# First conditioning in four groups, with three blocks of the first projection multiplied in between

## The chip, the cores and the metric

The kernel runs on one core of a Trainium2 chip. The core has five engines with an instruction stream each: TensorE (PE, matrix multiplication into PSUM), VectorE (DVE), ScalarE (ACT), GpSimd (POOL) and SyncE (SP, which only issues DMAs here). They are ordered against each other by semaphores alone. The metric is the device time of one execution in microseconds (us). The kernel before took 1631.94 us (median of 3 runs, 1627.99 to 1637.01).

## The reference, cut to what matters

The program is one step of a diffusion trunk of two layers: a state-space mixer (SSD), a feed-forward block, a gated-delta mixer (GDN) and a feed-forward block. There are 384 tokens (128 of context and 256 latents) of 1024 channels. The change touches only how it begins: shift and scale of the first sub-layer are computed from the conditioning vector, x is modulated with them, and the result goes through the first projection.

```python
def adaln_params(cond, w_ada, b_ada):
    ada = (jax.nn.silu(cond) @ w_ada + b_ada)[:, None, :]
    return tuple(jnp.split(ada, 6, axis=-1))

def modulate(x, shift, scale):
    return x * (1.0 + scale) + shift

def ssd_mixer(h, ...):
    proj = h @ w_in          # h = modulate(x, shift, scale), 1024 -> 6208 channels
    ...
```

Context and latents have a conditioning vector each, so a shift or a scale is two columns wide.

## The kernel before, in words

Channels lie on the 128 partitions: `xr` holds x as 8 tiles of 128 channels by 384 tokens. Weights come from HBM in blocks of 128 output channels by 1024 input channels (512 KB each) into a ring `raw` of four slots; SP issues the next load when the block that was in its slot has been used up. 16 such blocks of `w_ada` give the first shift (blocks 0 to 7) and scale (8 to 15), 49 blocks of `w_in` the first projection. TensorE multiplies `w_ada` blocks in full precision straight from the ring (`ada_block`, 8 instructions of which the hardware makes 16 records, semaphore `ada_used`); all 16 accumulate in PSUM bank 5, ScalarE copies the rows out (`ada_rows`), one matmul turns them into columns (`ada_columns`), VectorE adds the bias and adds 1 to the scale (`ada_ready`).

The projections are done in two halves per operand. A weight block is rounded by ScalarE (`whi`, `split_hi`), and GpSimd subtracts that from the block (`wlo`, `split_one_lo`); both have two slots. The input is split likewise: ScalarE writes the modulated and rounded `hhi`, VectorE the modulated x at full precision (`hmod`) and the rest `hlo` (`modulate_hi`, `modulate_lo`). Each of the 8 input tiles k then takes three matmuls of 384 columns (`whi` with `hhi`, `whi` with `hlo`, `wlo` with `hhi`), so that a block is 24 matmuls (lines 998 to 1000, `sin_pe`). Block 0 waits for each tile of the input in turn (`h_ready`), and holds the time-step rows; from block 1 on ScalarE and VectorE take each finished block out of PSUM through a short convolution.

The order is written out by hand on each engine. At other places of the kernel the first three blocks of a projection are prepared ahead of their input in a buffer of their own (`head_w`, `HEAD = 3`) and multiplied together, tile by tile, by `multiply_head`; the first projection does not use it before.

## Time and profile before

| | |
|---|---|
| median of 3 runs | 1631.94 us |
| lowest, highest | 1627.99, 1637.01 us |
| the profiled execution | 1631.33 us |
| its span, first to last instruction | 1629.2 us |
| instructions in it | 30876 |
| DMA traffic | 209.63 MB |

The rows further down come from that one profiled execution. Its start times are in us from the span's start. A matmul's record gives when it began and how long it took; records of matmuls that follow each other overlap, so their pace is the distance of their starts. An engine's idle time stands in brackets behind a row, with what ended it.

### The profile page before, as it was taken

Reading aid. Unit: us, or ns where it says so; the run is one execution under the profiler, and the core shown is the slowest. Engines: PE = TensorE matmul, PEld = TensorE weight load, DVE = VectorE, ACT = ScalarE, POOL = GpSimd, SP = SyncE. Lnnn points to the kernel's source line nnn. Section 1 sums busy time; section 2 is a strip of 40 time slices with the busy share of each in tenths; the row PEclk is TensorE's granted clock in tenths of the full one; section 3 lists DMA queues with packets and bytes.
Section 4 is the critical chain, followed back from the end, with each engine's and each line's share of the span. In section 5 each row is a group of like instructions: output and inputs, shape, how many; then the busy total and the mean of one; then the engine's idle time right before and its main releaser. Section 6 shows DMA issues by size and latency. Waiting matters only on the chain.

```text
span 1629.2 us, 30876 instructions
## 1 busy us (share of the span) xinstructions
PE 1540.5 (95%) x11703; PEld 1464.4 (90%) x11703; DVE 873.0 (54%) x1811; ACT 789.6 (48%) x1426; POOL 903.9 (55%) x516
## 2 busy tenths in 40 slices
PE   4999998999999999999999999999988999999996
PEld 2899997888898999999999989788778989999996
DVE  0633202777436777712573449498873247777323
ACT  1654435777335544423676663554543344544333
POOL 0455555677572555657255556777753644555552
PEclk9999999999999999999999999899979999999998
DMA  9334446887551444434134323101124433444430
GB/s 332 103 117 130 126 123 211 301 296 269 177 157 52 129 124 121 152 120 154 52 91 156 104 91 104 40 27 40 40 45 138 140 94 104 129 125 129 138 125 39
DMA packets 57729, 209.63 MB, mean 129 GB/s; under 512 B 6288, under 2 KB 6416, under 8 KB 57232
## 3 DMA queue, kind: packets, MB, share of 16 engines
q1 hardware_dynamic: 56464, 205.96, 39.1%
q10 hardware_dynamic: 1152, 2.10, 0.3%
q8 instruction: 79, 1.29, 0.3%
q14 instruction: 34, 0.28, 0.0%
HBM read 200.63 MB, written 7.41 MB: 128 GB/s over the span
## 4 chain that ended last, share of the span: by engine, by line
PE 77%; issue 10%; POOL 5%; DVE 4%; ACT 3%; DMA 1%; POOLq 0%; DVEq 0%; SPq 0%; ACTq 0%
PE ps L755 6%; PE ps L757 6%; PE ps L756 6%; PE ps L663 6%; PE ps L664 6%; PE ps L665 6%; PE ps L998 4%; PE ps L1000 4%; PE ps L999 4%; PE ps L2699 3%; PE ps L2701 3%; PE ps L2700 3%; POOL wlo L318 3%; PE ps L388 2%; PE ps L1803 2%
## 5 line engine op out<-in xcount | busy, mean ns | idle before, releaser
L318 POOL TENSOR_TENSOR wlo<-raw,whi 128x1024 fp32r<-128x1024 f32 (+1 forms) x195 | 494.3, 2535 | 447.4 <-ACT whi L306 447.1
L306 ACT ACTIVATE whi<-raw 128x1024 fp32r<-128x1024 f32 (+1 forms) x241 | 265.7, 1103 | 523.1 <-PE ps L665 188.9
L755 PE MATMUL ps<-hhi,whi 128*128 128x384 f32 x656 | 219.8, 335 | 2.4 <-POOL wlo L318 1.9
L829 DVE SCALAR_TENSOR_TENSOR evac<-ps,vec,evac 128x189 f32<-128x189 f32 (+3 forms) x440 | 166.5, 412 | 99.6 <-ACT evac L770 70.0
L757 PE MATMUL ps<-hhi,wlo 128*128 128x384 f32 x656 | 219.2, 334 | 0.0
L756 PE MATMUL ps<-hlo,whi 128*128 128x384 f32 x656 | 219.1, 334 | 0.0
L2464 POOL TENSOR_TENSOR wlo<-raw,whi 128x1024 fp32r<-128x1024 f32 x46 | 111.2, 2417 | 124.3 <-ACT whi L306 124.3
L998 PE MATMUL ps<-hhi,whi 128*128 128x384 f32 x392 | 133.3, 340 | 10.6 <-DVE hlo L450 9.9
L999 PE MATMUL ps<-hlo,whi 128*128 128x384 f32 x392 | 132.0, 337 | 0.0
L1000 PE MATMUL ps<-hhi,wlo 128*128 128x384 f32 x392 | 131.9, 337 | 0.0
L2699 PE MATMUL ps<-hhi,whi 128*128 128x384 f32 x368 | 126.5, 344 | 0.7 <-POOL wlo L2464 0.7
L755 PEld LDWEIGHTS ps<-hhi,whi 128*128 128x128 f32 x656 | 123.1, 188 | 4.3 <-issue 3.2
L2701 PE MATMUL ps<-hhi,wlo 128*128 128x384 f32 x368 | 123.6, 336 | 0.0
L2700 PE MATMUL ps<-hlo,whi 128*128 128x384 f32 x368 | 123.5, 336 | 0.0
L756 PEld LDWEIGHTS ps<-hlo,whi 128*128 128x128 f32 x656 | 123.1, 188 | 0.0
L757 PEld LDWEIGHTS ps<-hhi,wlo 128*128 128x128 f32 x656 | 123.1, 188 | 0.0
L723 DVE SCALAR_TENSOR_TENSOR xr<-ps,ada,xr 128x128 f32<-128x128 f32 x64 | 23.8, 413 | 183.1 <-PE ps L665 183.0
L663 PE MATMUL ps<-ghi,whi 128*128 128x384 f32 x352 | 118.6, 337 | 1.3 <-POOL wlo L318 1.3
L665 PE MATMUL ps<-ghi,wlo 128*128 128x384 f32 x352 | 117.6, 334 | 0.0
L664 PE MATMUL ps<-glo,whi 128*128 128x384 f32 x352 | 117.6, 334 | 0.0
L663 PE MATMUL ps<-yhi,whi 128*128 128x384 f32 x256 | 88.5, 346 | 4.2 <-POOL wlo L318 4.2
L664 PE MATMUL ps<-ylo,whi 128*128 128x384 f32 x256 | 86.9, 340 | 0.0
(350 smaller groups left out, 3507.7 us busy)
## 6 DMA issues: line engine op xcount, KB each, us to landing
raw<-w_in_in SPq DMA_DIRECT2D x98, 512.0 KB, 3.5
raw<-w_ada_in SPq DMA_DIRECT2D x96, 512.0 KB, 4.5
raw<-w_up_in SPq DMA_DIRECT2D x88, 512.0 KB, 3.5
raw<-w_down_in SPq DMA_DIRECT2D x32, 704.0 KB, 4.1
raw<-w_out_in SPq DMA_DIRECT2D x32, 512.0 KB, 3.5
qe<-e_keep SPq DMA_DIRECT2D x8, 512.0 KB, 6.9
s<-s_ssd_in SPq DMA_DIRECT2D x8, 256.0 KB, 4.5
o_ssd_out<-st_sb ACTq DMA_DIRECT2D x8, 256.0 KB, 2.2
```

The lines of the kernel that those rows point to most:

```text
L306: act.activation(whi[:, z.mod(SPL), 0:p.kt * P], raw[:, b.mod(RAW), 0:p.kt * P], ACT.Copy).then_inc(hi_ready, 1)
L318: pool.tensor_tensor(wlo[:, z.mod(SPL), 0:p.kt * P], raw[:, b.mod(RAW), 0:p.kt * P], whi[:, z.mod(SPL), 0:p.kt * P].bitcast(F32), ALU.subt ...
L663: pe.matmul(out, a, rhi[:, h, :], start=(r == 0), stop=False)
L664: pe.matmul(out, a, rlo[:, l, :], start=False, stop=False)
L665: mm = pe.matmul(out, b, rhi[:, h, :], start=False, stop=(r == 2 * p.kt - 1))
L755: pe.matmul(out, a, hhi[:, k, :], start=(k == 0), stop=False)
L756: pe.matmul(out, a, hlo[:, k, :], start=False, stop=False)
L757: mm = pe.matmul(out, b, hhi[:, k, :], start=False, stop=(k == DT - 1))
L998: pe.matmul(out, a, hhi[:, k, :], start=(k == 0), stop=False)
L999: pe.matmul(out, a, hlo[:, k, :], start=False, stop=False)
L1000: mm = pe.matmul(out, b, hhi[:, k, :], start=False, stop=(k == DT - 1))
L2699: pe.matmul(out, a, hhi[:, k, :], start=(k == 0), stop=False)
```

## The change

The 16 `w_ada` blocks are taken in four groups of four: group g has the two shift blocks and the two scale blocks of input tiles 2g and 2g+1. Each group has a PSUM bank of its own (5 or 6), its own copy of rows by ScalarE, its own turning matmul, and two small VectorE instructions for bias and 1 + scale. ScalarE and VectorE modulate two tiles of x after each group; the full-precision product goes to PSUM banks 2, 3 and 7 and no longer to `hmod` in SBUF. Blocks 0 to 2 of the first projection are loaded in the ring behind the second group, split into `head_w` by ScalarE and GpSimd, and multiplied by `multiply_head` in three pieces: tiles 0 and 1 ahead of group 2, tiles 2 to 5 ahead of group 3, tiles 6 and 7 after it. x is loaded behind the first four `w_ada` blocks; the masks and the constant for GDN are loaded later, and ScalarE's copy of the latter moves from the start to step 11 of the projection.

```diff
+            if name == "ada_first":
+                for j in range(HEAD):
+                    taken[8 + j] = ("head", j + 1)
+                raw_n += HEAD
...
-        def multiply_head(pe, n, banks):
-
-            pe.wait_ge(head_lo, HEAD * (n + 1))
+        def multiply_head(pe, n, banks, lo=0, hi=DT):
+
+            pe.wait_ge(head_lo, HEAD * (n + 2))
             w_hi, w_lo = head_w
-            for k in range(DT):
+            for k in range(lo, hi):
...
-        def ada_first_pe(pe):
+        def start_pe(pe):
+            def blocks(g):
+                bank = 5 + g % 2
+                if g > 1:
+                    pe.wait_ge(ada_ready, 2 * g - 2)
+                for a in range(4):
+                    ada_block(pe, Idx(4 * g + a + HEAD * (g // 2)), bank, a, 4)
+                pe.wait_ge(ada_row, g + 1)
+                ada_columns(pe, 4, bank)
+
             pe.wait_ge(cond_silu, 1)
-            for j in range(ADA_1):
-                ada_block(pe, Idx(j), 5, j, ADA_1)
-            pe.wait_ge(ada_row, 1)
-            ada_columns(pe, ADA_1, 5)
+            blocks(0)
+            blocks(1)
+            multiply_head(pe, -1, (4, 0, 1), 0, 2)
+            blocks(2)
+            multiply_head(pe, -1, (4, 0, 1), 2, 6)
+            blocks(3)
+            multiply_head(pe, -1, (4, 0, 1), 6, 8)
...
+        def start_act(act):
+            for g in range(4):
+                act.wait_ge(ada_used, 4 * g + 4)
+                if g:
+                    act.wait_ge(ada_tr, g)
+                ada_rows(act, 5 + g % 2, 4)
+                act.wait_ge(ada_ready, 2 * g + 2)
+                act.wait_ge(x_in, 16)
+                for t in (2 * g, 2 * g + 1):
+                    for a, b, c in SEQS:
+                        i = act.activation(hhi[:, t, a:b], xr[:, t, a:b], ACT.Identity, bias=ada[:, 0, t, c:c + 1],
+                                           scale=ada[:, 0, DT + t, c:c + 1])
+                    i.then_inc(h_hi, 1)
+                if g == 1:
+                    for k in range(HEAD):
+                        head_split_hi(act, "ada_first", k)
+            for k in range(2):
+                split_hi(act, phase["ssd_in"], Idx(HEAD + k))
...
+                dve.tensor_tensor(out[0], columns[0], bias[0], ALU.add).then_inc(ada_ready, 1)
+                dve.scalar_tensor_tensor(out[1], columns[1], 1.0, bias[1], ALU.add, ALU.add).then_inc(ada_ready, 1)
...
+                        i = dve.tensor_scalar(whole(t)[:, a:b], xr[:, t, a:b], ada[:, 0, DT + t, c:c + 1],
+                                              ada[:, 0, t, c:c + 1], ALU.mult, ALU.add)
...
             for s in range(N_IN):
                 t = s - 1
-                if s + 2 < N_IN:
+                if s == 3:
+                    split_hi(act, sin, Idx(HEAD + 3))
+                if HEAD + 4 <= s + 2 < N_IN:
                     split_hi(act, sin, Idx(s + 2))
                 if 0 <= t < CONV_T:
                     conv_centre(t)
+                if s == 2:
+                    split_hi(act, sin, Idx(HEAD + 2))
...
-                block(s, t % 4 if s else 4)
+                if s >= HEAD:
+                    block(s, t % 4)
...
-            load_first(sp, phase["ada_first"])
-            sp.dma_start(masks[:], io["masks"]).then_inc(masks_in, 16)
-            load_rest(sp, phase["ada_first"])
+            start_loads(sp, 0)
             sp.dma_start(xr[:], io["x"]).then_inc(x_in, 16)
-            load_first(sp, phase["ssd_in"])
...
+            start_loads(sp, 1)
+            for j in range(HEAD):
+                load_at(sp, phase["ssd_in"], j, 8 + j)
+            start_loads(sp, 2)
+            start_loads(sp, 3)
```

The new instructions stand like this. SP, at the program's start, before (`raw` is the ring, `xr` is x):

```order
L2809 DMA vec<-vec_in 128x945
L278 DMA raw<-w_ada_in 128x1024 x4
L2811 DMA masks<-masks_in 128x768
...
L278 ISA [waits ada_used]
L278 DMA raw<-w_ada_in 128x1024
...
L2813 DMA xr<-x_in 128x3072
L278 DMA raw<-w_in_in 128x1024 [waits ada_used] x4
```

SP at the same place, after:

```order
L2849 DMA vec<-vec_in 128x945
L273 DMA raw<-w_ada_in 128x1024 x4
L2851 DMA xr<-x_in 128x3072
L273 DMA raw<-w_ada_in 128x1024 [waits ada_used] x4
L273 DMA raw<-w_in_in 128x1024 [waits ada_used] x3
L273 DMA raw<-w_ada_in 128x1024 [waits ada_used]
L273 DMA raw<-w_ada_in 128x1024 [waits head_lo] x3
L273 DMA raw<-w_ada_in 128x1024 [waits ada_used] x4
```

x is now ahead of the second group, three projection blocks are ahead of the third, and three loads of the third group wait for GpSimd's head splits (`head_lo`).

TensorE between the last `w_ada` block and the first projection, before:

```order
L388 MATMUL ps<-raw,scond 32x128 [waits raw_in3]
L388 MATMUL ps<-raw,scond 32x128 x7
L395 MATMUL ps<-vec,arow 128x32 [waits ada_row]
L998 MATMUL ps<-hhi,whi 128x384 [waits masks_in,h_lo,h_hi,lo_ready]
L999 MATMUL ps<-hlo,whi 128x384
L1000 MATMUL ps<-hhi,wlo 128x384
```

TensorE after the second group, after:

```order
L402 MATMUL ps<-vec,arow 128x8 [waits ada_row]
L358 MATMUL ps<-hhi,head_hi 128x384 [waits h_hi,head_lo]
L359 MATMUL ps<-hhi,head_lo 128x384
...
L362 MATMUL ps<-hlo,head_hi 128x384 [waits h_lo]
...
L395 MATMUL ps<-raw,scond 32x128 [waits raw_in3,ada_ready]
L395 MATMUL ps<-raw,scond 32x128 x7
```

The head matmuls now stand between the conditioning groups, and the first of them waits for all three blocks in `head_lo`, so that the third group waits behind it.

ScalarE from the copy of the rows, before:

```order
L415 ACTIVATE arow<-ps 128x128 [waits ada_used]
L306 ACTIVATE whi<-raw 128x1024 [waits blk_done,raw_in0]
L306 ACTIVATE whi<-raw 128x1024 [waits blk_done,raw_in1]
L436 ACTIVATE hhi<-xr,ada 128x128 [waits x_in,ada_ready]
L436 ACTIVATE hhi<-xr,ada 128x256
```

ScalarE in the second and third group, after:

```order
L441 ACTIVATE arow<-ps 128x128 [waits ada_tr,ada_used]
L456 ACTIVATE hhi<-xr,ada 128x128 [waits x_in,ada_ready]
L456 ACTIVATE hhi<-xr,ada 128x256
L456 ACTIVATE hhi<-xr,ada 128x128
L456 ACTIVATE hhi<-xr,ada 128x256
L335 ACTIVATE head_hi<-raw 128x1024 [waits raw_in0]
L335 ACTIVATE head_hi<-raw 128x1024 [waits raw_in1]
L335 ACTIVATE head_hi<-raw 128x1024 [waits raw_in2]
```

The weight splits that stood ahead of the modulation now stand behind the modulation of tiles 2 and 3.

## Rows read from the trace of the kernel before

**Rows 1.** The page: busy time by engine, and the chain by engine.
```profile
PE 1540.5 (95%) x11703; PEld 1464.4 (90%) x11703; DVE 873.0 (54%) x1811; ACT 789.6 (48%) x1426; POOL 903.9 (55%) x516
...
PE 77%; issue 10%; POOL 5%; DVE 4%; ACT 3%; DMA 1%; POOLq 0%; DVEq 0%; SPq 0%; ACTq 0%
```
**Rows 2.** Busy time by stretch: engines, granted clock, DMA share, GB/s.
```profile
0.00:31.20 31.20, 17.30 (x256) 9.56 (x256) 0.47 (x1) 1.50 (x2) 0.20 (x4) 1.00 0.92 332
31.20:39.80 8.60, 0.64 (x3) 0.54 (x3) 1.78 (x6) 4.11 (x8) 2.92 (x2) 1.00 0.89 362
39.80:50.50 10.70, 8.29 (x24) 5.82 (x25) 9.88 (x21) 6.24 (x14) 2.08 (x1) 1.00 0.33 99
```
**Rows 3.** Timeline, loads and conditioning matmuls: start, us, engine, line, [idle before].
```profile
3.20 0.45 SPq L2811 DMA_DIRECT2D masks<-masks_in  x1
...
10.31 1.08 PE L388 MATMUL ps<-raw,scond 128*32 128x128 f32 x16 [0.18 <-DMA raw<-w_ada_in]
12.58 1.08 PE L388 MATMUL ps<-raw,scond 128*32 128x128 f32 x16 [1.19 <-DMA raw<-w_ada_in]
...
13.83 1.08 PE L388 MATMUL ps<-raw,scond 128*32 128x128 f32 x16 [0.17 <-DMA raw<-w_ada_in]
...
24.77 0.34 SPq L2813 DMA_DIRECT2D xr<-x_in  x1
...
30.11 1.08 PE L388 MATMUL ps<-raw,scond 128*32 128x128 f32 x16 [0.59 <-DMA raw<-w_ada_in]
```
**Rows 4.** Timeline, from the last conditioning block to the modulation.
```profile
31.26 0.28 ACT L415 ACTIVATE arow<-ps 128x128 f32<-128x128 f32 x1 [27.08 <-PE ps L388]
...
32.57 0.17 DVE L405 TENSOR_SCALAR ada<-ada 128x16 f32<-128x16 f32 x1
34.57 0.67 DVE L445 TENSOR_SCALAR hmod<-xr,ada 128x128 f32<-128x128 f32 x2 [1.83 <-DMA xr<-x_in]
```
**Rows 5.** Timeline, first weight splits and the modulation.
```profile
36.88 4.99 POOL L318 TENSOR_TENSOR wlo<-raw,whi 128x1024 fp32r<-128x1024 f32 x2 [36.43 <-ACT whi L306]
...
37.98 7.11 ACT L436 ACTIVATE hhi<-xr,ada 128x128 fp32r<-128x128 f32 x16
...
39.57 2.71 DVE L445 TENSOR_SCALAR hmod<-xr,ada 128x128 f32<-128x128 f32 x2
...
42.79 0.66 DVE L445 TENSOR_SCALAR hmod<-xr,ada 128x128 f32<-128x128 f32 x2
...
43.97 0.66 DVE L445 TENSOR_SCALAR hmod<-xr,ada 128x128 f32<-128x128 f32 x2
```
**Rows 6.** Timeline of TensorE, matmuls of the first projection.
```profile
40.25 0.52 PE L999 MATMUL ps<-hlo,whi 128*128 128x384 f32 x1
...
40.57 0.52 PE L1000 MATMUL ps<-hhi,wlo 128*128 128x384 f32 x1
...
50.66 0.35 PE L998 MATMUL ps<-hhi,whi 128*128 128x384 f32 x1
...
59.00 0.33 PE L998 MATMUL ps<-hhi,whi 128*128 128x384 f32 x1
...
68.12 0.41 PE L998 MATMUL ps<-hhi,whi 128*128 128x384 f32 x1 [0.63 <-POOL wlo L318]
```
**Rows 7.** TensorE by stretch: busy time, granted clock, DMA share, GB/s.
```profile
260.00:262.00 2.00, 2.00 (x33) 0.52 0.80 304
```
**Rows 8.** Timeline of TensorE over the same stretch and around it.
```profile
259.72 0.61 PE L1283 MATMUL ps<-masks,proj 128*128 128x128 f32 x3 [2.30 <-DVE gm_s L1414]
...
260.68 1.94 PE L388 MATMUL ps<-raw,scond 128*32 128x128 f32 x32
...
263.68 1.08 PE L388 MATMUL ps<-raw,scond 128*32 128x128 f32 x32
```
**Rows 9.** Timeline of ScalarE, step 12 of the first projection.
```profile
105.86 1.06 ACT L306 ACTIVATE whi<-raw 128x1024 fp32r<-128x1024 f32 x1 [4.94 <-PE ps L1000]
```
**Rows 10.** The page: weight loads, KB each, us to landing.
```profile
raw<-w_in_in SPq DMA_DIRECT2D x98, 512.0 KB, 3.5
```

More of the change, by code:

```diff
@@ new lines, in start_pe @@
+        def start_pe(pe):
[3 more added lines that the diff above has]
+                    pe.wait_ge(ada_ready, 2 * g - 2)
+                for a in range(4):
+                    ada_block(pe, Idx(4 * g + a + HEAD * (g // 2)), bank, a, 4)
+                pe.wait_ge(ada_row, g + 1)
+                ada_columns(pe, 4, bank)
+            pe.wait_ge(cond_silu, 1)
+            blocks(0)
[5 more added lines that the diff above has]
+            multiply_head(pe, -1, (4, 0, 1), 6, 8)
@@ new lines, in start_dve, with whole @@
+        def start_dve(dve):
+            def whole(t):
+                return ps[:, (2, 3, 7)[t % 3], 0:TOK]
+            for g in range(4):
+                bank = 5 + g % 2
+                columns = [ps[:, bank, 4 * q:4 * q + 4].rearrange("p (n c) -> p n c", c=2) for q in range(2)]
+                first = (2 * g, 8 + 2 * g)
+                bias = [v("b_ada")[:, n:n + 2].unsqueeze(2).to_broadcast([P, 2, 2]) for n in first]
+                out = [ada_flat[:, n:n + 2, :] for n in first]
+                dve.wait_ge(ada_tr, g + 1)
+                dve.tensor_tensor(out[0], columns[0], bias[0], ALU.add).then_inc(ada_ready, 1)
+                dve.scalar_tensor_tensor(out[1], columns[1], 1.0, bias[1], ALU.add, ALU.add).then_inc(ada_ready, 1)
+                dve.wait_ge(ada_ready, 2 * g + 2)
+                dve.wait_ge(x_in, 16)
+                for t in (2 * g, 2 * g + 1):
+                    if t >= 3:
+                        dve.wait_ge(h_lo, t - 2)
+                    for a, b, c in SEQS:
+                        i = dve.tensor_scalar(whole(t)[:, a:b], xr[:, t, a:b], ada[:, 0, DT + t, c:c + 1],
+                                              ada[:, 0, t, c:c + 1], ALU.mult, ALU.add)
+                    i.then_inc(h_mod, 1)
+                    dve.wait_ge(h_mod, t + 1)
+                    dve.wait_ge(h_hi, t + 1)
+                    dve.tensor_tensor(hlo[:, t, :], whole(t), hhi[:, t, :].bitcast(F32), ALU.subtract).then_inc(h_lo, 1)
@@ L2838, in _ @@
                 if lay == 0:
-                    split_lo(pool, phase["ssd_in"])
+                    for j in range(HEAD):
+                        head_split_lo(pool, "ada_first", j)
+                    split_lo(pool, phase["ssd_in"], HEAD)
                     ssd_pool(pool)
```

96 lines of the change are left out of this document (34 added, 62 removed).

## The prediction, made before the changed kernel ran

> **What bounds the kernel now.** I read the busy times and the chain by engine first, then the timeline of the first 70 us, because the change touches nothing behind them but the numbers that semaphores are waited for and the place of one copy. TensorE is busy for 95% of the span and makes up 77% of the chain [rows 1]: what the change can move is how long the rest of the kernel, which is TensorE's, is kept from starting. The stretches show the start in three parts [rows 2]. Up to 31.2 us TensorE is busy for 17.3 us with conditioning blocks and waits for loads at a DMA share of 0.92. From 31.2 to 39.8 it has 0.64 us of work. From 39.8 to 50.5 it does 24 matmuls, block 0 of the first projection, at the pace of the modulation. Blocks 1 and 2 follow without a break, and block 3 starts at 59.00 [rows 6]. That time is my mark: from block 3 on both kernels do the same work in TensorE, so the difference is that of block 3's start, and of the stalls close behind it.
>
> 48 matmuls from 50.66 to 59.00 make 0.174 us each at the 2.4 GHz level; the pair at 40.25 and 40.57 is 0.32 apart, the 1.2 GHz level [rows 6]. By that pace block 5 should start at 67.3, and it starts at 68.12, released by GpSimd's split [rows 6]: a stall of 0.8 us.
>
> **The change, step by step.** Times are those of the profiled execution.
>
> *Loads up to the second group.* The fourth conditioning block starts at 10.31; blocks that follow each other in the queue are 1.25 us apart (12.58 and 13.83), and the 2.27 from 10.31 to 12.58 has the 384 KB of masks in it [rows 3]. In their place now stand the 1536 KB of x, three blocks' worth: 3.8 us. So x lands at 14.1, and the second group's blocks at 15.4, 16.6, 17.9 and 19.1; the last is used up 1.08 later, at 20.2. If x takes as long as it did before, from 30.11 to 34.57 [rows 3, 4], it is 0.7 later. The first group is modulated in the meantime.
>
> *From used blocks to columns.* The last old block ends at 31.19; the scale is ready at 32.74 [rows 3, 4]: 1.55 us. The new chain has the same four steps on fewer columns, so the second group's columns are ready at 21.8.
>
> *Modulation and head splits.* 16 instructions of ScalarE take 7.11 [rows 5], so two tiles (4 instructions) take 1.8: 23.6. Only then come the three head splits. ScalarE's takes 1.06 [rows 9] and GpSimd's 2.5 (two in 4.99) [rows 5], one behind the other: 23.6 + 1.1 + 3 x 2.5 = 32.2. TensorE's first head matmul waits for the third of them. It therefore idles from about 21.5 to 32.2, longer than the idle time that the change is to fill. This is the step that decides the forecast.
>
> *TensorE from there to block 3.* The work is 72 head matmuls and 8 conditioning blocks. A matmul costs 0.174 or 0.32 as above; a conditioning block 1.08 at the lower level [rows 3] and 0.54 at the upper (two in 1.08) [rows 8].
> - First 18 matmuls, after a long idle time: lower level, 5.8, to 38.0.
> - Third group: three of its loads wait for the three GpSimd splits (27.2, 29.7, 32.2) and land 3.5 us later [rows 10], the last at 35.7, so they are in time. Four blocks between 2.2 and 4.3 us; I take 3.2, to 41.2, and 1.0 for rows and turning: 42.2.
> - 36 matmuls, 6.3 at the upper and 11.5 at the lower level; I take 7.7, since TensorE has been busy since 32.2: 49.9. The fourth group's loads follow the third group's blocks from 39 us on, 3.5 for the first and 1.25 for each after it, the last by about 46.5: in time.
> - Fourth group: 2.2, to 52.1; its columns 1.55 later, at 53.7.
> - VectorE does a tile in 1.17 us (42.79 to 43.97) [rows 5], so `hlo` of tile 7 is there at 56.0 and the head blocks end at about 56.8.
> - Block 3's own split waits in ScalarE behind the last modulation: 53.7 + 1.8 + 1.1, then 2.5 on GpSimd: 59.1. TensorE idles from 56.8 to 59.1.
>
> So block 3 starts at 59.1 instead of 59.00. The work of three blocks is done early, but it now stands in a chain with the groups it was put between: two column chains, and one more split, come one after the other where before there were one chain and no split.
>
> *Clock behind the gap.* After an idle time of 2.30 us before 259.72 the granted clock is 0.52 [rows 7, 8]: 32 conditioning records take 1.94 instead of 1.08, and the upper level is back by 263.68 [rows 8]. That is some 3.4 us at half speed, worth 1.7 us. The gap before block 3 has that size, so I charge 1.7; the bounds are 0 (the gap comes out shorter) and 2.5.
>
> *Stall at block 5.* In the new order the table loads of ScalarE fall partly into the wait for block 3. The 0.8 goes; ScalarE's later steps leave about 0.4 at block 7 (between 0 and 1).
>
> *Moved and small edits.* The constant's copy (a 128x1024 copy, 1.06) moves to step 11, behind which ScalarE idles 4.94 us [rows 9]: free; without that cover it would be 1.06. Before, one VectorE pair for tile 1 took 2.71 instead of 0.66 while GpSimd split block 1 [rows 5]; that stall goes, and it is part of the 59.00 of before, not a further gain. Masks and constant are loaded later, where loads leave room.
>
> VectorE's product now goes to PSUM. Bounds: no change, or 0.3 us on each of the last two tiles, from the 0.66 of a pair, as half of it would be slower by as much again [rows 5]. I take nothing; the range holds 0.6. The Trainium skill (VectorE: DVE Perf Modes, section Mode 2×_2P) says that a one-source instruction is doubled in pace only between SBUF operands; by that rule the last columns' path to `hlo` would grow by about 0.4, estimated from its one element per cycle at 0.96 GHz. No row here shows the case.
>
> *Sum.* +0.1 (block 3) + 1.7 (clock) - 0.8 + 0.4 (stalls) = +1.4 us. The profiled execution took 1631.33, 2.1 above its span and 0.6 below the median; so 1632.7, which is 0.8 above the median of the runs shown.
>
> **Rivals.**
> - *The clock stays up.* If the upper level came at once at 32.2 and held, the pieces are 3.1 (to 35.7 with the wait for the last load), 2.2, 1.0, 6.3, 2.2, 1.55, 1.8, 1.1 and 2.5: block 3 at 54.4, with no loss at the gap and no stall: -5.4, 1625.9. For it: the row at 263.68, full pace amid small work. Against it: the first matmuls after the 7.6 us idle before 39.8 ran at the lower level, 0.32 apart.
> - *The clock stays down (slower).* Place: the second stretch of 36 head matmuls and the conditioning blocks at its sides. At 0.32 throughout it costs 3.8 more, the fourth group 2.1, the third 1.1: +7.0, 1639.7. It decides once the lower level lasts over more than about half of those 36; then the whole is slower by 0.3% or more. For it: conditioning blocks ran at 1.08 all through the first 31 us though TensorE was busy for 17.3 of them [rows 2, 3], so they did not raise the clock. Against it: in block 0, matmuls of this kind did. The Trainium skill (TensorE: Matmul & The Clock Gate, Part 1) has the half clock as the default, which activity releases and idleness brings back; the trace agrees with both halves (0.52 after 2.30 us idle) [rows 7, 8]. By that rule each wait that the new order adds is a chance to fall back, and this rival is what it would make of many.
> - *The splits are not what TensorE waits for.* If x and the second group landed together and early, or the splits ran beside the modulation, the heads would start up to 3 us sooner: 1629.7. Against it: in each engine's order the splits stand behind the modulation of tiles 2 and 3.
>
> **How the numbers follow.** Chances: forecast 0.60, with its own range of 1629.5 to 1636; clock up 0.13; clock down 0.14; earlier splits 0.13. The time is the forecast's, 1632.7. The range goes to just inside the first two rivals, 1625.5 to 1639. Two medians of this kernel can be told apart from about 0.5%, 8 us, since three runs spread over 9. No case gives a gain of that size; only the spread of runs with the clock up could: 0.07. A loss of it needs the clock down and a little more: 0.09. Within: 0.84.
>
> **What would show it.** In the new trace: x landing near 14 us; the second group's last block used near 20; three GpSimd splits end to end, ending near 32; the first head matmul right behind the third of them, at 0.32 pace; block 3 near 59, released by GpSimd, with a gap over 2 us before it and a granted clock near 0.5 behind it. The forecast is wrong if head matmuls start before 30 us, if the 36 run mostly at one level (which of the two says which rival), or if the difference arises anywhere behind 75 us.

## The result: faster by 0.3%, block 3 starts 5.0 us earlier

The changed kernel took 1627.01 us (median of 20 executions, 1623.88 to 1634.43), the kernel before 1632.0 us (20 executions, 1627.63 to 1639.8). The ratio is 0.997, with a 95% interval of 0.9959 to 0.9981. The forecast was 1632.7 us, 0.8 us above the kernel before, and its likeliest case was a small loss. The time lies inside the range, but it moved the other way: the change gains about 5 us (3 to 7 by the interval), nearest to the first rival, "The clock stays up" (1625.9 us).

The mark of the prediction, the start of block 3, shows it. Before it was 59.00 [rows 6], now it is 53.97. The page says nothing of it: engine sums and chain by engine of the changed kernel have TensorE at 95% of the span and 78% of the chain, 95% and 77% before [rows 1].

Here is the new start in the timeline of the changed kernel (start, duration, engine, line; idle time ahead of it in brackets), from x to block 3. L456 is ScalarE's modulation, L335 and L340 are the head splits, L358 the first of the head matmuls, L395 conditioning blocks, L402 the turning matmul, L1036 the first matmul of a projection block.

```profile
14.21 1.86 ACT L456 ACTIVATE hhi<-xr,ada 128x128 fp32r<-128x128 f32 x4 [2.33 <-DMA xr<-x_in]
...
19.23 1.08 PE L395 MATMUL ps<-raw,scond 128*32 128x128 f32 x16 [0.15 <-DMA raw<-w_ada_in]
...
21.61 1.86 ACT L456 ACTIVATE hhi<-xr,ada 128x128 fp32r<-128x128 f32 x4 [0.95 <-DVE ada L477]
...
23.38 2.93 ACT L335 ACTIVATE head_hi<-raw 128x1024 fp32r<-128x1024 f32 x3
24.50 6.94 POOL L340 TENSOR_TENSOR head_lo<-raw,head_hi 128x1024 fp32r<-128x1024 f32 x3 [24.04 <-ACT head_hi L335]
31.49 0.69 PE L358 MATMUL ps<-hhi,head_hi 128*128 128x384 f32 x1 [10.18 <-POOL head_lo L340]
...
34.86 0.44 PE L359 MATMUL ps<-hhi,head_lo 128*128 128x384 f32 x1
35.14 0.34 PE L358 MATMUL ps<-hhi,head_hi 128*128 128x384 f32 x1
...
36.46 1.95 PE L395 MATMUL ps<-raw,scond 128*32 128x128 f32 x64
...
39.06 0.43 PE L358 MATMUL ps<-hhi,head_hi 128*128 128x384 f32 x1
...
45.52 1.96 PE L395 MATMUL ps<-raw,scond 128*32 128x128 f32 x64
...
48.56 1.86 ACT L456 ACTIVATE hhi<-xr,ada 128x128 fp32r<-128x128 f32 x4 [0.74 <-DVE ada L477]
...
49.69 0.41 PE L358 MATMUL ps<-hhi,head_hi 128*128 128x384 f32 x1 [1.43 <-ACT hhi L456]
...
51.45 5.05 POOL L322 TENSOR_TENSOR wlo<-raw,whi 128x1024 fp32r<-128x1024 f32 x2 [20.01 <-ACT whi L310]
...
53.97 0.41 PE L1036 MATMUL ps<-hhi,whi 128*128 128x384 f32 x1 [0.89 <-POOL wlo L322]
54.22 0.34 PE L1037 MATMUL ps<-hlo,whi 128*128 128x384 f32 x1
```

Read it from the top. x is there at 14.2, the second group's last block is used at 20.31 (19.23 and 1.08), its columns are ready at about 21.6. Three splits of GpSimd stand end to end and finish at 31.44; the first head matmul follows and TensorE has waited 10.18 us for it. Up to here it is the chain that was predicted. Then comes what was not: the pace is 0.32 us a matmul for only 3.6 us. From 35.1 on the records last 0.34 instead of 0.52, and from there TensorE is at its upper level up to block 3 and beyond, through the two groups of conditioning blocks (64 records in 1.95) and through the waits of 1.43 and 0.89 us.

The profiled execution of the changed kernel was the slowest of its 20 (1634.43 us, span 1632.6), so its end cannot be set against that of before; the milestones can. Block 3 starts 5.0 us earlier; the first projection's last matmuls start at 251.3 instead of 254.8; the GDN projection's last at 1030.9 instead of 1032.3, and the second out-projection's last at 1327.6 instead of 1324.0. What is lost between the last two is far behind anything that the change touches; run e11 below repeats the kernel and does not show it.

### The profile page after: what moved, and what is told of

The parts are those of the page before. It is cut to its first block, busy times and chain, and to the rows that moved or that the text cites. A ratio compares the mean times of both kernels' runs of the same rounds, so it can differ in the third digit from the quotient of the medians.

```text
span 1632.6 us, 30687 instructions
## 1 busy us (share of the span) xinstructions
PE 1543.7 (95%) x11709; PEld 1471.4 (90%) x11709; DVE 875.7 (54%) x1817; ACT 790.8 (48%) x1429; POOL 905.0 (55%) x516
## 4 chain that ended last, share of the span: by engine, by line
PE 78%; issue 8%; ACT 4%; POOL 4%; DVE 4%; DMA 2%; SPq 0%; POOLq 0%; DVEq 0%; ACTq 0%
PE ps L790 6%; PE ps L792 6%; PE ps L791 6%; PE ps L698 6%; PE ps L700 6%; PE ps L699 6%; PE ps L1036 4%; PE ps L1037 4%; PE ps L1038 4%; PE ps L2739 3%; PE ps L2741 3%; PE ps L2740 3%; POOL wlo L322 3%; PE ps L395 2%; PE ps L1843 2%
## 5 line engine op out<-in xcount | busy, mean ns | idle before, releaser
L322 POOL TENSOR_TENSOR wlo<-raw,whi 128x1024 fp32r<-128x1024 f32 (+1 forms) x192 | 487.1, 2538 | 421.3 <-ACT whi L310 421.2
L790 PE MATMUL ps<-hhi,whi 128*128 128x384 f32 x656 | 219.8, 335 | 2.5 <-POOL wlo L322 2.0
L792 PE MATMUL ps<-hhi,wlo 128*128 128x384 f32 x656 | 219.2, 334 | 0.0
L791 PE MATMUL ps<-hlo,whi 128*128 128x384 f32 x656 | 219.1, 334 | 0.0
L2739 PE MATMUL ps<-hhi,whi 128*128 128x384 f32 x368 | 127.2, 346 | 0.7 <-POOL wlo L2504 0.7
L1036 PE MATMUL ps<-hhi,whi 128*128 128x384 f32 x368 | 123.9, 337 | 1.1 <-POOL wlo L322 0.9
L2741 PE MATMUL ps<-hhi,wlo 128*128 128x384 f32 x368 | 124.3, 338 | 0.0
L2740 PE MATMUL ps<-hlo,whi 128*128 128x384 f32 x368 | 124.0, 337 | 0.0
L1038 PE MATMUL ps<-hhi,wlo 128*128 128x384 f32 x368 | 123.7, 336 | 0.0
L1037 PE MATMUL ps<-hlo,whi 128*128 128x384 f32 x368 | 123.7, 336 | 0.0
L700 PE MATMUL ps<-yhi,wlo 128*128 128x384 f32 x256 | 87.0, 340 | 0.0
```

Of the source, the lines that this page charges most:

```text
L322: pool.tensor_tensor(wlo[:, z.mod(SPL), 0:p.kt * P], raw[:, b.mod(RAW), 0:p.kt * P], whi[:, z.mod(SPL), 0:p.kt * P].bitcast(F32), ALU.subt ...
L700: mm = pe.matmul(out, b, rhi[:, h, :], start=False, stop=(r == 2 * p.kt - 1))
L790: pe.matmul(out, a, hhi[:, k, :], start=(k == 0), stop=False)
L791: pe.matmul(out, a, hlo[:, k, :], start=False, stop=False)
L792: mm = pe.matmul(out, b, hhi[:, k, :], start=False, stop=(k == DT - 1))
L1036: pe.matmul(out, a, hhi[:, k, :], start=(k == 0), stop=False)
```

## The experiments

All times are set against the kernel before on the same chip. "Mark" is the start of block 3, the 73rd matmul of the first projection (three blocks of 24 come before it). "From the fourth block" is the mark less the start of the fourth conditioning block, up to which all kernels issue the same loads.

| run | what it is | mark, us | mark from the fourth block, us | median, us | ratio (95%) |
|---|---|---|---|---|---|
| before | | 59.00 | 48.69 | 1632.0 | 1 |
| changed | | 53.97 | 43.52 | 1627.01 | 0.997 (0.9959 to 0.9981) |
| e1 | before, x loaded early | 61.35 | 50.52 | 1634.24 | 1.0007 (0.9991 to 1.0024) |
| e2 | e1 with the product in PSUM | 59.16 | 48.70 | 1630.85 | 0.9993 (0.9976 to 1.001) |
| e3 | changed, VectorE splits the heads | 50.84 | 40.44 | 1626.0 | 0.9955 (0.9935 to 0.9975) |
| e4 | changed, heads behind all groups | 57.29 | 46.23 | 1628.05 | 0.9975 (0.9955 to 0.9994) |
| e5 | changed, 26 unused matmuls in the wait | 53.23 | 42.46 | 1624.07 | 0.9945 (0.9926 to 0.9964) |
| e6 | changed, wait ahead of block 3 longer | 56.42 | 45.68 | 1631.42 (one) | |
| e7 | changed, heads loaded one group earlier | 54.22 | 44.05 | 1627.31 | 0.9974 (0.9954 to 0.9995) |
| e8 | e7 with VectorE's splits | 51.42 | 40.63 | 1624.25 | 0.9942 (0.9923 to 0.9962) |
| e9 | e3 with unused matmuls in three waits | 50.48 | 39.65 | 1622.99 | 0.9942 (0.9925 to 0.996) |
| e10 | changed, wait of 5 us ahead of block 3 | 59.92 | 49.30 | 1625.58 (one) | |
| e11 | changed, once more | 53.51 | 43.57 | 1624.0 (one) | |
| e12 | e9 without one of the three fillings | 50.75 | 40.05 | 1622.19 | 0.993 (0.9905 to 0.9955) |

Intervals are about 0.2% to each side, some 3 us. So differences between kernels of a us or two are read from the mark, and single times (e6, e10, e11) from nothing but their traces: executions of one kernel spread over 10 us and more. A mark is one execution too. The fourth conditioning block starts at 10.31 before and between 9.94 and 11.06 in the others, ahead of anything that an edit touches. The two profiles of the changed kernel show what that does: their marks are 53.97 and 53.51, but 43.52 and 43.57 from the fourth block. Where 0.5 us matters, the fourth column is the one to read.

### e1 and e2: the order of the loads, and the product in PSUM

```diff
             load_first(sp, phase["ada_first"])
-            sp.dma_start(masks[:], io["masks"]).then_inc(masks_in, 16)
-            load_rest(sp, phase["ada_first"])
             sp.dma_start(xr[:], io["x"]).then_inc(x_in, 16)
+            load_rest(sp, phase["ada_first"])
+            sp.dma_start(masks[:], io["masks"]).then_inc(masks_in, 16)
```

> The kernel before with one edit: x is loaded behind the first four conditioning blocks instead of behind all sixteen, and the masks behind the sixteen. Theory A (the gain of 5 us comes from TensorE doing head matmuls between conditioning groups; the order of the loads is only part of it): conditioning ends some 2.5 us later, but the projection's first block is in the ring sooner, so the first projection matmul moves from 39.8 to about 37.5 and the time by -2 to -2.5 us. Theory B (the order of the loads is the whole gain, since x no longer stands between the last conditioning block and the first weight block): block 3 of the projection starts near 54 and the time falls by 5.

Measured: ratio 1.0007. Theory A's gain of 2.5 us did not come, and Theory B's of 5 is refuted. x takes the queue's time wherever it stands: the last conditioning block starts at 33.99 instead of 30.11 [rows 3], 3.9 us later, and the first matmul of block 0 at 42.17 instead of 39.79. The idle time ahead of the modulation (1.83 us for x, [rows 4]) went, but behind the copy of the rows ScalarE waits 2.71 us for the first weight block. By itself loading x early gains nothing here.

e2 adds the other half that the groups need, VectorE's product in PSUM:

```diff
-                    i = dve.tensor_scalar(hmod[:, t, a:b], xr[:, t, a:b], ada[:, 0, DT + t, c:c + 1],
+                    i = dve.tensor_scalar(whole(t)[:, a:b], xr[:, t, a:b], ada[:, 0, DT + t, c:c + 1],
...
-                dve.tensor_tensor(hlo[:, t, :], hmod[:, t, :], hhi[:, t, :].bitcast(F32), ALU.subtract).then_inc(h_lo, 1)
+                dve.tensor_tensor(hlo[:, t, :], whole(t), hhi[:, t, :].bitcast(F32), ALU.subtract).then_inc(h_lo, 1)
```

> As e1, and VectorE's product goes to PSUM, as in the changed kernel. Theory A: the pair that took 2.71 us beside GpSimd's split takes under 1 us, but each of the 8 tiles takes 1.36 instead of 1.17 (0.86 + 0.56 in the changed kernel's trace); net -0.5 us over e1, so -2.5 to -3 against before. Theory B: -5 or more against before.

Measured: ratio 0.9993, mark 59.16 against e1's 61.35. Neither theory's gain came. The 2.2 us between the two marks are not the work of PSUM. TensorE's timeline of e1, then of e2:

```profile
33.99 1.08 PE L388 MATMUL ps<-raw,scond 128*32 128x128 f32 x16 [1.48 <-DMA raw<-w_ada_in]
...
42.17 0.66 PE L998 MATMUL ps<-hhi,whi 128*128 128x384 f32 x1 [6.07 <-DVE hlo L450]
```

```profile
32.37 1.08 PE L388 MATMUL ps<-raw,scond 128*32 128x128 f32 x16 [0.18 <-DMA raw<-w_ada_in]
...
39.73 0.66 PE L1003 MATMUL ps<-hhi,whi 128*128 128x384 f32 x1 [5.25 <-DVE hlo L455]
```

Both kernels load the same blocks in the same order, and the last conditioning block, ahead of any product, is already 1.62 us earlier in e2. ScalarE's first weight split starts 2.38 us earlier (35.74 instead of 38.12, when its block has landed) and the first matmul of block 0 2.44 us. Between the fourth block and the last the loads moved 317 GB/s in e1 and 356 in e2. From the first matmul to the mark it is 19.21 us before, 19.18 in e1 and 19.43 in e2. So the product in PSUM is worth nothing at the mark, and e2, not e1, is the fair picture of the loads. What PSUM does is seen inside block 0. VectorE's and GpSimd's rows of e2, timeline:

```profile
36.88 4.68 POOL L318 TENSOR_TENSOR wlo<-raw,whi 128x1024 fp32r<-128x1024 f32 x2 [36.43 <-ACT whi L306]
39.02 0.56 DVE L455 TENSOR_TENSOR hlo<-ps,hhi 128x384 fp32r<-128x384 f32 x1 [3.08 <-ACT hhi L436]
39.50 0.85 DVE L450 TENSOR_SCALAR ps<-xr,ada 128x128 f32<-128x128 f32 x2
...
40.86 0.85 DVE L450 TENSOR_SCALAR ps<-xr,ada 128x128 f32<-128x128 f32 x2
```

A pair into PSUM takes 0.85 instead of 0.66, and a tile 1.36 instead of 1.17 (40.86 less 39.50, against [rows 5]): 0.2 a tile, inside the bound of 0.3 that the prediction gave. But the pair of tile 1 takes 0.85 too, while GpSimd splits; before it took 2.71 [rows 5]. That stall is gone, and GpSimd's two splits take 4.68 instead of 4.99. So the PSUM destination, which was charged at nothing, has a cost (the slower pair) and a gain (the lost collision), and by the mark they cancel. The Trainium skill (SBUF — State Buffer, section Who interferes with whom) has VectorE in its doubled mode and GpSimd lock each other out of a shared port pair; these rows agree, as only the pair that writes SBUF is held up. Its page VectorE: DVE Perf Modes (section Mode 2×_2P) restricts the doubled mode to SBUF operands; 0.66 against 0.85 agrees.

### e4: the heads multiplied last

```diff
             blocks(1)
-            multiply_head(pe, -1, (4, 0, 1), 0, 2)
             blocks(2)
-            multiply_head(pe, -1, (4, 0, 1), 2, 6)
             blocks(3)
-            multiply_head(pe, -1, (4, 0, 1), 6, 8)
+            multiply_head(pe, -1, (4, 0, 1), 0, 8)
```

> The changed kernel with one edit in TensorE's order: all four conditioning groups first, and the head multiplied in one piece behind them. Theory A: the groups now end at about 41 us by their loads, and the 72 head matmuls follow in some 14 us (the first at the lower clock): block 3 at about 56.4 instead of 54.0, time -2.5 us against before. Rival (interleaving is the whole gain): block 3 at 59 or later, no gain against before.

Measured: mark 57.29, ratio 0.9975. TensorE now takes conditioning blocks while GpSimd splits, but the ring lets them in one at a time, the last three of the third group each behind a split (TensorE's timeline of e4):

```profile
26.81 1.08 PE L395 MATMUL ps<-raw,scond 128*32 128x128 f32 x16 [4.91 <-DMA raw<-w_ada_in]
31.12 1.08 PE L395 MATMUL ps<-raw,scond 128*32 128x128 f32 x16 [3.22 <-DMA raw<-w_ada_in]
...
43.29 0.67 PE L358 MATMUL ps<-hhi,head_hi 128*128 128x384 f32 x1
```

and the 72 head matmuls go in one piece from 43.29 to 57.29, without a wait before block 3.

With e2 and e4 the change can be put in a row of steps, by the fourth column, with the marks as they are in brackets: x early and the product in PSUM together +0.01 (+0.16); groups, with heads split ahead of their use, -2.47 (-1.87); the multiplication in between -2.71 (-3.32); in all -5.17 (-5.03). Each step is the difference of two single executions, so the last two are known to about 0.6 us. The first is no gain: e2's last conditioning block is used 2.3 us later than before, and what follows makes it up.

### e3, e7 and e8: who splits the heads, and when

```diff
                 if g == 1:
+                    for k in range(HEAD):
+                        head_split_lo(dve, "ada_first", k)
...
-                    for j in range(HEAD):
-                        head_split_lo(pool, "ada_first", j)
```

> The changed kernel with one edit: VectorE, idle there, does the three head subtractions (head_lo) instead of GpSimd. Theory A (TensorE waits for the three splits end to end, 6.94 us on GpSimd): at some 1.1 us each behind ScalarE's the last is ready at 28.0 instead of 31.4, the first head matmul follows, and all behind it moves: -3.4 us against the changed kernel, -8.4 against before. Rival (the third and fourth groups' loads are the bound by then): the first head matmul still moves by 3.4, block 3 by under 1 us, and the time by about -5.5 against before.

Measured: mark 50.84, ratio 0.9955. TensorE's and VectorE's timeline of e3:

```profile
24.48 3.49 DVE L340 TENSOR_TENSOR head_lo<-raw,head_hi 128x1024 fp32r<-128x1024 f32 x3
...
28.02 0.69 PE L358 MATMUL ps<-hhi,head_hi 128*128 128x384 f32 x1 [6.76 <-DVE head_lo L340]
```

VectorE does a split in 1.16 us where GpSimd takes 2.31, and TensorE's wait falls from 10.18 to 6.76. All of the 3.4 us but 0.3 arrives at the mark. By the median no gain over the changed kernel is shown: the intervals overlap. So the three splits are on the path, as the prediction had it ("the step that decides the forecast"), and its third rival ("the splits are not what TensorE waits for") is refuted.

e7 loads the heads right behind x and multiplies them behind every group; e8 is e7 with VectorE's splits.

```diff
-            start_loads(sp, 1)
             for j in range(HEAD):
-                load_at(sp, phase["ssd_in"], j, 8 + j)
+                load_at(sp, phase["ssd_in"], j, 4 + j)
+            start_loads(sp, 1)
```

> The changed kernel in another order: the three head blocks are loaded behind x and ahead of the second group, split behind the modulation of tiles 0 and 1, and multiplied two tiles at a time behind each of the four groups (0 and 1 ahead of group 1). Theory A (TensorE's 10.2 us wait for the head splits is the largest idle time left, and it can be filled because ScalarE and GpSimd idle from 16 to 20 us): first head matmul at about 24 instead of 31.5, block 3 near 50, time -4 us against the changed kernel. Rival (every group's loads are then held back by the head splits, so that the loads bound the start): block 3 at 53 or later, no gain.

> As e7, with the head subtractions on VectorE as in e3. Theory A: the last head split at about 20, head matmuls from there, block 3 near 46.5, time -7.5 us against the changed kernel, about -12 against before. Rival (the loads bound it): the first head matmul moves to 20 but block 3 stays at 49 or later.

Measured: in e7 the first head matmul starts at 23.78, 7.7 us earlier than in the changed kernel, and the mark is 54.22, no earlier (0.5 later by the fourth column). In e8 they are 21.00 and 51.42. Marks of 50 and 46.5 were expected; the rival's numbers came, but not for its reason, as TensorE waits for a load only once behind the heads' start, for 0.30 us in e7. TensorE's timeline of e7 shows waits behind each group:

```profile
34.00 0.41 PE L358 MATMUL ps<-hhi,head_hi 128*128 128x384 f32 x1 [1.43 <-ACT hhi L457]
...
41.46 0.41 PE L358 MATMUL ps<-hhi,head_hi 128*128 128x384 f32 x1 [1.43 <-ACT hhi L457]
...
49.45 0.41 PE L358 MATMUL ps<-hhi,head_hi 128*128 128x384 f32 x1 [1.43 <-ACT hhi L457]
...
50.23 0.51 PE L358 MATMUL ps<-hhi,head_hi 128*128 128x384 f32 x1
...
53.42 0.44 PE L359 MATMUL ps<-hhi,head_lo 128*128 128x384 f32 x1
```

Each group is used up, its rows go through ScalarE (0.40), the turning matmul, VectorE and ScalarE's first tile (1.43), and TensorE has nothing of its own to do meanwhile, since the work it has belongs to this group. In the changed kernel the piece behind the third group begins with tiles 2 and 3, which are long there, and only the last group shows the 1.43. So of the 7.7 us, 2.9 went into two more waits of 1.43. The second group's own 2.6 us of work now stands behind the first heads. The clock took some 2.5: the first 18 heads ran at half pace to their end (6.04 us, to 29.82, instead of 4.97), and the records fall to 0.52 again at 50.23, for some 3.2 us. The wait of 0.89 ahead of block 3 is gone.

### e5, e6, e10: the clock

The forecast differs from what happened by the clock more than by anything else, so three runs go at it. e5 puts 26 unused matmuls of 384 columns into the 10 us wait:

```diff
             blocks(1)
+            pe.wait_ge(h_hi, 4)
+            pe.wait_ge(h_lo, 4)
+            for _ in range(26):
+                pe.matmul(ps[:, 7, 0:TOK], hhi[:, 0, 0:P], hhi[:, 0, :], start=True, stop=True)
             multiply_head(pe, -1, (4, 0, 1), 0, 2)
```

> The changed kernel with 26 extra matmuls of 384 columns on TensorE, written to a PSUM bank that nobody reads then, in its idle time ahead of the first head matmul (from about 24.6 us on); nothing else changes. Theory A (the first head matmuls ran at the 1.2 GHz level because TensorE had idled 10.2 us, and that costs 1.8 us): the 18 head matmuls take 3.1 instead of 4.97 us, block 3 starts at about 52.2 instead of 53.97, time -1.8 us against the changed kernel. Rival (the loads of the third group, the last landing near 35.1, are what the third group waits for by then): block 3 moves by under 0.5 us.

Measured: the first 18 head matmuls take 3.3 us (31.93 to 35.26) instead of 4.97, and the third group starts 1.2 us earlier. Then the last piece falls to the lower level behind the same wait of 1.43 at which the changed kernel kept the upper one. TensorE's timeline and window of e5 (in a window: busy time of the engines, then granted clock, DMA share and GB/s):

```profile
48.48 0.66 PE L358 MATMUL ps<-hhi,head_hi 128*128 128x384 f32 x1 [1.43 <-ACT hhi L460]
48.94 0.52 PE L359 MATMUL ps<-hhi,head_lo 128*128 128x384 f32 x1
...
52.02 0.34 PE L358 MATMUL ps<-hhi,head_hi 128*128 128x384 f32 x1
...
53.23 0.33 PE L1040 MATMUL ps<-hhi,whi 128*128 128x384 f32 x1
...
49.00:52.00 3.00, 3.00 (x11) 3.00 (x10) 1.32 (x3) 2.10 (x3) 1.77 (x1) 0.52 1.00 397
```

That costs about 1.5 us, and 0.9 of it is paid out of the wait for GpSimd's split, which is gone here: block 3 follows at 53.23 without a gap, 0.7 earlier than in the changed kernel (1.1 by the fourth column), where 1.8 was expected.

e6 and e10 make the wait ahead of block 3 longer by unused copies of ScalarE in front of its split, two in e6 and four in e10; e10 also keeps TensorE busy behind the last two groups with six unused matmuls each, so that the last piece of heads runs at the upper level.

```diff
+            act.activation(small[:, 0:3 * TOK], xr[:, 0:3, :].rearrange("p a b -> p (a b)"), ACT.Copy)
+            act.activation(proj[:, 28:31, :], xr[:, 0:3, :], ACT.Copy)
             for k in range(2):
                 split_hi(act, phase["ssd_in"], Idx(HEAD + k))
```

> The changed kernel with two extra copies of 1152 columns on ScalarE ahead of block 3's weight split, so that TensorE idles about 3.0 us before block 3 instead of 0.89. The prediction's term for the clock (an idle time of 2.3 us brings the 1.2 GHz level for 3 to 4 us): block 3's first matmuls are 0.32 us apart, granted clock near 0.5, and block 3 takes about 5.8 us instead of 4.2. Rival (after full-width matmuls a wait of this size does not lower the clock; before, it came behind small conditioning matmuls): 0.174 us apart from the second matmul on.

> The changed kernel with four copies of 128x1152 by ScalarE (1.05 us apart, results not used) ahead of block 3's split, and six unused matmuls of 384 columns in each of the waits behind the third and the fourth group, so that the last piece of heads ends at the upper level. The wait before block 3 should be 3.5 to 5 us instead of 0.89, and block 3 start near 58.5. The prediction's clock step (behind a wait of 2.3 us the matmuls go 0.32 apart for some 3.4 us): the first matmuls of block 3 last 0.52 and start 0.32 apart for 2 to 4 us. Rival (matmuls behind such a wait go at the upper level): 0.34 each, 0.174 apart, from the second on, as they did behind 0.89 and 1.42.

Measured. In e6 the wait came out at 1.42 us, since the last piece of heads ran at half pace and used up the rest; behind it the matmuls went at 0.174 from the second on. In e10 it is 5.07, and the clock is down. TensorE's timelines of e6, then of e10:

```profile
50.03 0.66 PE L358 MATMUL ps<-hhi,head_hi 128*128 128x384 f32 x1 [1.43 <-ACT hhi L456]
...
56.42 0.41 PE L1038 MATMUL ps<-hhi,whi 128*128 128x384 f32 x1 [1.42 <-POOL wlo L322]
56.67 0.34 PE L1039 MATMUL ps<-hlo,whi 128*128 128x384 f32 x1
```

```profile
59.92 0.66 PE L1047 MATMUL ps<-hhi,whi 128*128 128x384 f32 x1 [5.07 <-POOL wlo L322]
60.38 0.53 PE L1048 MATMUL ps<-hlo,whi 128*128 128x384 f32 x1
...
63.58 0.45 PE L1049 MATMUL ps<-hhi,wlo 128*128 128x384 f32 x1
63.87 0.34 PE L1047 MATMUL ps<-hhi,whi 128*128 128x384 f32 x1
...
61.00:64.00 3.00, 3.00 (x11) 3.00 (x11) 2.96 (x6) 0.35 (x1) 1.12 (x1) 0.53 0.59 193
```

12 matmuls take 3.95 us (59.92 to 63.87) where 2.09 would do at 0.174: 1.9 us lost. The prediction's clock step (after an idle time of 2.30 us some 3.4 us at half speed, worth 1.7) is thus right as a mechanism and about right in size, here behind 5.07 and in e12 below behind 1.95; no run has a wait of 2.3 ahead of block 3. Wrong was that this kernel has such a wait. Its wait is 0.89.

### e9 and e12: VectorE's splits and a busy TensorE together

```diff
             blocks(0)
             blocks(1)
+            fill(5, 18, 2)
             multiply_head(pe, -1, (4, 0, 1), 0, 2)
             blocks(2)
+            fill(6, 6, 4)
             multiply_head(pe, -1, (4, 0, 1), 2, 6)
             blocks(3)
+            fill(5, 6, 6)
```

`fill(bank, count, tiles)` waits for so many modulated tiles and multiplies tile 0 with itself into a bank that nobody reads. e12 is e9 without the line `fill(6, 6, 4)`.

> The changed kernel with the three second halves of the heads made by VectorE, and with matmuls whose result is not used in TensorE's waits: 18 of 384 columns behind the second group's columns, 6 behind the third group's and 6 behind the fourth's (PSUM bank 5, 6, 5, nobody reads them). Theory (what is left of the start is a chain of waits; TensorE's clock is a second cost that useful or useless work in the waits removes): in the run with the heads by VectorE the first 18 head matmuls went 0.32 apart until about 32.0 us and block 3 started at 50.84; with 18 matmuls from 21.5 on the first head matmul stays near 28.0 but the 18 take 3.3 instead of 5.0, so block 3 starts at 49.2 to 49.6, and the last piece of heads goes 0.174 apart whatever came before it. Time 1.3 to 1.7 us below the run with VectorE's splits in the same set, so 1624 to 1625. Rival (the matmuls stand in the way as much as they help): block 3 at 50.8 or later, time as the run with VectorE's splits, 1626.

> The run before without the six unused matmuls behind the third group: the piece of heads that follows begins with tiles 2 and 3, which have long been modulated, so there they stood in no wait and cost 6 x 0.174 = 1.04 us (34.56 to 35.69 in that run). The 18 matmuls behind the second group and the 6 behind the fourth stay. Theory: from the second group's columns (21.08 there) to block 3 (50.48) it took 29.40 us, and 30.18 with VectorE's splits alone (20.66 to 50.84); now 28.3 to 28.4. Block 3 starts at 49.2 to 49.5, and the time is 1.0 us lower than with all three fillings: 1622 to 1623.5, ratio 0.993 to 0.994. Rival (another wait takes it: the fourth group's loads, which follow the third group's blocks): block 3 at 50.2 or later, and a wait for a load ahead of the fourth group's blocks.

Measured: marks of 50.48 and 50.75 where 49.2 to 49.6 and 49.2 to 49.5 were expected, ratios of 0.9942 and 0.993; both expectations of the mark missed. TensorE's timelines say why, of e9 first, then of e12:

```profile
21.53 5.79 PE L434 MATMUL ps<-hhi 128*128 128x384 f32 x18
28.45 0.44 PE L358 MATMUL ps<-hhi,head_hi 128*128 128x384 f32 x1 [1.13 <-DVE head_lo L340]
...
34.56 1.29 PE L434 MATMUL ps<-hhi 128*128 128x384 f32 x6
```

```profile
21.42 4.97 PE L434 MATMUL ps<-hhi 128*128 128x384 f32 x18
28.34 0.69 PE L358 MATMUL ps<-hhi,head_hi 128*128 128x384 f32 x1 [1.95 <-DVE head_lo L340]
33.23 1.95 PE L395 MATMUL ps<-raw,scond 128*32 128x128 f32 x64
...
28.30:31.00 2.70, 2.67 (x8) 2.67 (x9) 0.00 (x0) 0.00 (x0) 0.00 (x0) 0.50 0.99 288
```

In e9 the 18 unused matmuls ran at half pace to their end, the wait behind them was 1.13 us, and the heads went at full pace: the third group started 3.32 us after the first head matmul. Six unused matmuls then stood in front of work that was ready (34.56), which cost the 1.04 us that e12 takes out. In e12 the clock rose within the same 18, they ended 0.8 us sooner, the wait grew to 1.95, and behind that the clock was down again: the 18 head matmuls took 4.89 us. The one gain paid for the other. So here unused matmuls helped where they ended 0.75 (e5) or 1.13 us (e9) ahead of the work that was to profit, and not where they ended 1.95 us ahead of it (e12). By the fourth column e9 is 0.8 us and e12 0.4 us earlier than e3.

Both are faster than the kernel before by 0.6 to 0.7%. e12's interval (up to 0.9955) lies below the changed kernel's (from 0.9959), e9's just touches it; against e3, e5 and e8 (0.9942 to 0.9955) neither can be told apart. The simplest of them that does no unused work is e3: one loop moved from GpSimd to VectorE.

### e11: the changed kernel once more

> The changed kernel once more, nothing edited. If the 5 us that its profiled execution lost between the middle of the GDN stage and its end belong to that one execution, this one has block 3 at 54.0 and the same head start, and its span is 1621 to 1628. If they belong to the kernel, the span is 1632 again, with the second out-projection ending about 3.6 us later than before's.

Measured: mark 53.51, span 1622.2 us, 7.0 below that of before. The first projection's last matmuls start at 250.8, the GDN projection's at 1027.0 and the second out-projection's at 1317.0, against 254.8, 1032.3 and 1324.0 before. Its fourth conditioning block starts 0.5 us earlier than in the first profile, which is the whole difference of the two marks. So the loss behind 1030 us in the first profile belongs to that execution, not to the kernel.

## Why the prediction was wrong, step by step

Predicted and measured, each step's own share of the difference at the mark in the last column (negative: sooner than predicted).

| step, as the prediction put it | predicted | measured | share |
|---|---|---|---|
| x lands | 14.1 | 14.2 | |
| second group's last block used | 20.2 | 20.31 | |
| columns, modulation, head splits; first head matmul | 32.2 | 31.49 | -0.7 |
| first 18 matmuls "lower level, 5.8", to | 38.0 | 36.46 (4.97) | -0.8 |
| third group "I take 3.2", and 1.0 for rows and turning, to | 42.2 | 39.06 (2.60) | -1.6 |
| 36 matmuls "I take 7.7", to | 49.9 | 45.52 (6.46) | -1.2 |
| fourth group 2.2 and its columns 1.55, to | 53.7 | 48.56 (3.04) | -0.8 |
| modulation and block 3's split, 5.4 | 59.1 | 53.97 (5.41) | 0.0 |

The shares add up to the 5.1 us by which block 3 came before its forecast. Behind it stand two more terms: "Clock behind the gap" +1.7, measured 0 (0.89 us of wait, and 0.34 from the second matmul on); and the stalls, -0.8 and +0.4, where the new trace's list of waits has nothing for TensorE from 54 to 80 us but the 0.89 at block 3. And one that the prediction did not have: from 96.5 to 99.9 us both profiles of the changed kernel lose about 1.6 us at the lower level (last section), so that the lead at the first projection's end is 3.5 and 4.0.

- **What held.** The order of the steps and what releases what: x at 14, the second group at 20.3, the splits end to end, the first head matmul behind the third of them at 0.32 pace, block 3 released by GpSimd. The last row is exact. A modulated pair of tiles took 1.86 (predicted 1.8).
- **The step that failed is "TensorE from there to block 3", in its level of the clock.** The first 18 were charged at the lower level to their end, the third group and the 36 at values between the two. It lasted from 31.49 to 35.1, 3.6 us, and was over before the third group. The third group at the upper level is 64 records in 1.95 with 0.65 for rows and turning, and the 36 take 6.46, close to the 6.3 that the prediction gave for that level. These three pieces are -3.7 of the -5.1. The size that was missing stood in the prediction itself: its clock step behind the gap has the upper level back after some 3.4 us of work [rows 8]. Used on the first 18 too it gives about 4.7 us (an estimate: some ten matmuls at 0.32, the rest at 0.174) and all that follows at the upper level. The other case in the trace of before, block 0, has the level back too, but only somewhere between 40.57 and 50.66 [rows 6], with waits in between, and I took values between the bounds. A value between two levels is one that the engine never has for long.
- **The columns' chain and GpSimd's splits were a little too long.** From the last used block to columns it takes 1.3 us with the second group (20.31 to 21.61) and 1.1 with the fourth, where TensorE's turn is at the upper level (0.39 instead of 0.60); I had 1.55 for each. A head split takes 2.31, not 2.5. Together these are the -0.7 of the first head matmul and most of the fourth group's -0.8.
- **The gap before block 3 was a difference of two sums, and one of them left work out.** I let the head blocks end 0.8 us behind the last `hlo`, 3.1 behind the last columns. But the last piece is 18 matmuls that can begin only with tile 6: 1.13 us from the columns (48.56 to 49.69) and 3.39 of work, so the heads end 4.5 behind them, and of the 5.4 for block 3's split 0.89 is left to wait, not 2.3. The rule for what a long wait does to the clock was right (e10); the long wait was not there.
- **Product in PSUM**, "I take nothing": the pair takes 0.86 instead of 0.66. That is 0.2 a tile, below the bound of 0.3, and 0.4 over the last two tiles, as the estimate beside it had it. It stays hidden, because ScalarE's two tiles take 1.86 and VectorE's last `hlo` is there before its matmuls are.
- **Moved and small edits**: free, as predicted.
- **The rivals.** "The clock stays up" had block 3 at 54.4 and 1625.9 us, measured 53.97 and 1627.01. Its argument against ("the first matmuls after the 7.6 us idle before 39.8 ran at the lower level") was true here too and cost less than thought, as the level lasted 3.6 us. That its number is so near is in part luck: it had the first 18 done by 35.7, 0.8 us before they were, and had everything from there 1.2 us too long, above all the column chains. "The clock stays down" did not happen in the changed kernel, though e5, e6, e7, e8 and e12 show its mechanism over one piece of heads each, at about 1.5 us. The forecast had a chance of 0.60, the rival that came nearest 0.13.

## What to carry to other kernels

Where a sum is made of stretches at either clock level, work it out once at each level and ask which waits decide between them; do not charge a mean. Taking the input apart so that its first tiles are ready early pays when the engine has work that belongs to an earlier group during each hand-over (the changed kernel's second piece), and gives nothing more when it waits for the group just finished (e7). And look who makes the operand that all of it waits for: moving three splits to an idle engine that does them in half the time was worth 3.1 us at the mark, about as much as putting the multiplication in between.

## What the runs showed of the hardware

- **The same wait was followed by either level.** Pace behind a wait, by trace: 0.89 us (changed), 1.13 (e9) and 1.42 (e6): upper level. 1.43, each time behind a group of conditioning blocks, a wait of 0.40 and the turning matmul: upper in both profiles of the changed kernel and e3, lower in e5 and e6, in e7 upper twice and the third time lower 0.8 us later, in e8 upper twice and once lower within 1.8 us. 1.95 (e12), 2.30 [rows 8] and 5.07 (e10): lower. What decides between them at 1.43 stays open. Each time it is down it costs 1.5 to 1.9 us on matmuls of this size. The Trainium skill (TensorE: Matmul & The Clock Gate, Part 1) has the half clock come back with idleness; that agrees with 5.07, and 1.43 us of it is enough in some executions.
- **The clock can fall with TensorE busy.** In the changed kernel (both profiles) and in e12, but in none of the other eleven traces, it falls behind 30 small matmuls of 32 and 64 columns. TensorE's timeline and window of the changed kernel:

```profile
92.96 0.97 PE L1056 MATMUL ps<-small,masks 128*128 128x32 f32 x8
...
96.00 0.41 PE L1057 MATMUL ps<-small,masks 128*128 128x64 f32 x2
96.22 0.42 PE L1036 MATMUL ps<-hhi,whi 128*128 128x384 f32 x1
...
97.07 0.52 PE L1036 MATMUL ps<-hhi,whi 128*128 128x384 f32 x1
...
95.00:100.00 5.00, 5.00 (x26) 5.00 (x26) 1.34 (x4) 1.75 (x4) 1.72 (x1) 0.66 0.45 154
```

  From 96.5 to 99.9 the records last 0.52, with the engine busy all 5.00 us of the window: about 1.6 us of the 5.0 gained at block 3 are given back here in these executions. Before, the same matmuls stood at 98.07 to 101.3 and nothing fell. Why three traces of fourteen show it was not settled; no run here moved only these matmuls.
- **The granted clock of a window can read 1.00 where the pace is half.** From 31 to 34 us the changed kernel's window says 1.00, and its matmuls are 0.32 apart with records of 0.52; in e11 the same stretch says 0.50 at the same pace. Up to the first change of level in a trace, go by the records.
